# Memory attention divided by token tile in place of by heads, inside a one-core transformer block

## Chip, cores and metric

One core of a Trainium2 chip runs the whole block in one launch. The metric is device time in microseconds (us), median of the runs. Engines: TensorE (PE, with its weight loads as PEld), VectorE (DVE), ScalarE (ACT), GpSimd (POOL) and SyncE (SP), whose queue issues nearly all of the transfers from device memory.

## What is computed

A block on x of 256 tokens by 1024: a mixer (gated delta rule and sparse attention, projected and added to x), then attention over a memory of 256 rows, then a mixture of 32 experts, then a last norm. All is float32. The part that the change touches is the memory attention, with its neighbours:

```python
x = x + mixed @ w_mix_out[l]
x = x + memory_cross_attention(rms_norm(x, xattn_norm_g[l]), rms_norm(mem, mem_norm_g[l]),
                               xattn_w_q[l], xattn_w_kv[l], xattn_w_o[l])
x = x + moe_ffn(rms_norm(x, ffn_norm_g[l]), ...)

def memory_cross_attention(h, m, w_q, w_kv, w_o):   # 4 heads of 128
    q = (h @ w_q).reshape(bsz, seq, XATTN_HEADS, XATTN_DH)
    ...
    s = jnp.einsum('bthd,bmhd->bhtm', q, k).astype(jnp.float32) * (XATTN_DH ** -0.5)
    p = jax.nn.softmax(s, axis=-1)
    o = jnp.einsum('bhtm,bmhd->bthd', p, v).reshape(bsz, seq, XATTN_HEADS * XATTN_DH)
    return (o.astype(h.dtype) @ w_o)
```

## The kernel before

Every engine has its own program, written out by hand, and they are tied together by semaphores that count up; each engine works strictly in the order of its program. Tokens are in two tiles of 128 (t = 0, 1). PSUM has eight banks of 512 float32 columns, PB[0] to PB[7].

Weights of the projections come in chunks of 256 columns through a ring of four slots (`chunks`, `RING`). SP issues chunk n when `proj_done` has reached n - 3, that is when the chunk four places earlier is used up (L432 to L436). `proj_taken` counts the results read out of PSUM, with 2 to begin with. The mix projection has chunks N_MIX to N_MIX + 3, the memory query two chunks (N_XQ, N_XQ + 1), the memory output four (N_XO on). The key and value of the memory are computed much earlier.

The weights of the experts are a stream of 192 units of 2 MB, six for an expert, in nine places. SP issues units 0 to 3 ahead of chunk N_XQ, behind a wait for `mixed` = 4 (L422 to L427), units 4 and 5 ahead of chunk N_XO + 2 (L428), 6 and 7 when `proj_done` says that the output projection is through (L446), unit 8 behind the router's products (`lg_mm`, L449), and each later one when `unit_used` says that the unit nine places earlier is used up (L412).

The order on TensorE from the mixer's end on (L844 to L869): branch products (`chunk_n`), a wait for `mixed` = 4, the mix projection (`into_stream`, L821: for each tile four groups of 256 output columns, with the tokens of the tile as the stationary side), which near its end also transposes the normalised tile 0 (`turn_tile(2, 0)`). Then:

```python
            warm(6, bank=0)
            turn_tile(2, 1)
            pe.wait_ge(s["hT_n"], 12)
            chunk_n(N_XQ, hT)
```

`warm` (L479) multiplies constants and its results are read by no one. `chunk_n` makes queries of two heads for both tiles at once, 32 instructions of 256 columns (a float32 product is two instructions). `scores` (L780) makes one step of scores: before, step 8 has heads 0 and 1, step 9 heads 2 and 3, each for both tiles. VectorE takes the maximum (`maxima`, L1542), ScalarE the exponential with its sum (`exps`, L1222), VectorE divides (`weights`, L1559), TensorE transposes (`turned`, L790), ScalarE copies the transposed weights (`turned`, L1232, `tp_taken`), TensorE multiplies by the values, ScalarE copies the result to `xoT` (`pv_ok`). The two steps follow each other with warm products between (`WARM_STEP`), and the output projection (`into_stream(N_XO, xoT, XH, 3)`) waits for both (`pv_ok` = 6).

VectorE adds the projections to X (`residual`, L1587), scales the rows by the norm (`scale_rows`, L1343, L1332) and writes the transposed tile to `hT` (`norm_out`, L1347, counted by `hT_n`); ScalarE computes the norms (`norm`, L1034). The router, the gather of expert 0 (`gather_mm`) and its first products (`gate_up(0)`) follow on TensorE.

In the trace nearly all products stand at L473 and transposes at L477, ScalarE's activations at L1032, VectorE's helpers at L1329, L1332 and L1335: these are helper lines, so the tiles and times tell them apart.

Of the kernel before, what the change touches and what calls it, by code (L numbers as in the profile page):

```python
# [14 lines left out]
P = 128  # L15
# [21 lines left out]
WARM_FIRST, WARM_STEP = 12, (4, 4)  # L37
# [60 lines left out]
def build(nc, a):  # L98
# [72 lines left out]
    with ctx:  # L171
# [140 lines left out]
        sc_mm sc_read mx_ok ex_ok pn_ok tp_mm tp_taken cs_mm cs_max cs_exp cs_ok ct_mm ct_ok pv_mm pv_ok  # L312
        zsig z_ok mb_ok mixed
# [71 lines left out]
        def memory_step(j):  # L385
            return dict(q=lambda m: xqT[:, 2 * j + m // 2, m % 2 * P:(m % 2 + 1) * P], k=lambda m: xkT[:, 2 * j + m // 2, :],
                        n=TT, S=S2[j], PT=lambda kt: PTx[:, kt, 2 * j:2 * j + 2, :].rearrange("p h (t n) -> p (h t) n", n=P), gate=None)
# [83 lines left out]
        def _(pe):  # L471
# [349 lines left out]
            def into_stream(n0, src, kt, n):  # L821
# [3 lines left out]
                for t in range(TT):  # L825
                    for c in range(4):
                        slot = (n0 + c) % RING
                        w = ring[:, slot, 0:kt * SLOT].rearrange("p (k n) -> p k n", k=kt)
                        if t == 0:
                            pe.wait_ge(ring_in[slot], 16 * ((n0 + c) // RING + 1))  # L830
                        for k in range(kt):
                            last = mm(PB[6 * t + c // 2][:, (c % 2) * SLOT:(c % 2 + 1) * SLOT], src[:, k, t * P:(t + 1) * P], w[:, k, :], k == 0, k == kt - 1)
                        if t == 1:
                            last.then_inc(s["proj_done"], 1)
                        elif c % 2:
                            last.then_inc(s["res_mm"], 1)
                        if t == 1 and c == (1 if kt == KT else 2):
                            turn_tile(n, 0)
# [6 lines left out]
            pe.wait_ge(s["mixed"], 4)  # L845
            into_stream(N_MIX, mixT, KT, 2)
            pe.wait_ge(s["proj_taken"], N_XQ + 2)
            warm(6, bank=0)
            turn_tile(2, 1)
            pe.wait_ge(s["hT_n"], 12)  # L850
            chunk_n(N_XQ, hT)
            pe.wait_ge(s["proj_taken"], N_XQ + 3)
            scores(8)
            chunk_n(N_XQ + 1, hT)
            pe.wait_ge(s["proj_taken"], N_XQ + 4)
            scores(9)
            pe.wait_ge(s["ex_ok"], 9)
            for j in range(2):
                warm(WARM_STEP[j], bank=2)
                turned(8 + j)  # L860
                pe.wait_ge(s["tp_taken"], 9 + j)
                for h in range(2 * j, 2 * j + 2):
                    o = PB[j][:, (h % 2) * SEQ:(h % 2 + 1) * SEQ]
                    for kt in range(TT):
                        last = mm(o, xv[:, kt, h * DH:(h + 1) * DH], PTx[:, kt, h, :], kt == 0, kt == 1)
                last.then_inc(s["pv_mm"], 1)
            warm(2, bank=2)
            pe.wait_ge(s["pv_ok"], 6)
            into_stream(N_XO, xoT, XH, 3)  # L869
# [160 lines left out]
        def _(act):  # L1030
# [228 lines left out]
            for j in range(2):  # L1259
                act.wait_ge(s["proj_done"], N_XQ + j + 1)  # L1260
                fn(flat2(xqT[:, 2 * j:2 * j + 2, :]), PB[(N_XQ + j) % 2]).then_inc(s["proj_taken"], 1)
                exps(8 + j)
            for j in range(2):
                turned(8 + j)
                act.wait_ge(s["pv_mm"], 5 + j)
                fn(flat2(xoT[:, 2 * j:2 * j + 2, :]), PB[j]).then_inc(s["pv_ok"], 1)
# [58 lines left out]
        def _(dve):  # L1325
# [281 lines left out]
            for j in range(2):  # L1607
                maxima(8 + j)
                weights(8 + j)
# [256 lines left out]
```

## Time and profile before

| | us |
|---|---|
| median of 3 runs (lowest to highest) | 1500.62 (1499.58 to 1500.69) |
| profiled execution, its own time | 1501.04 |
| span of the profiled execution | 1499.2 |
| PE busy in the span | 1392.5 (93%) |
| DVE, ACT, POOL busy | 432.3, 212.7, 70.0 |
| data moved | 470.53 MB, 314 GB/s over the span |

The span runs from the first to the last instruction; the time holds what lies around it as well. All other times of the trace are us from the span's start. A busy share is a mean over stages with different limits, so it doesn't say which engine sets the end; the chain of waits does, stage by stage. In rows by line the numbers behind the first bar are busy time and mean ns of one instruction; matmuls are pipelined, so the mean of one is longer than the step from one to the next. A busy time in a timeline row holds the end of the last product, some 0.17 us for TensorE. A bracket in a timeline row is the idle time of the engine ahead of it, and what ended it.

### The profile page before, as it was taken

How to read it: one execution, taken by the hardware profiler on the slowest of the kernel's cores; microseconds unless marked ns; L12 is line 12 of the kernel's file. 1: busy time of each engine (PE TensorE's matmuls, PEld its weight loads, DVE VectorE, ACT ScalarE, POOL GpSimd, SP SyncE). 2: the span in 40 equal slices, each digit the busy share in tenths (PEclk: the TensorE clock that was granted, in tenths of full speed). 3: DMA queues.
4: the chain of work that ended last, by engine and by line, in shares of the span. 5: the costliest groups of instructions: out<-in, count | busy, mean ns of one | idle time of the engine just before them, and what ended most of it. 6: DMA issues, size and time to landing. Idle time of an engine off the chain costs nothing.

```text
span 1499.2 us, 16755 instructions
## 1 busy us (share of the span) xinstructions
PE 1392.5 (93%) x7108; PEld 773.2 (52%) x7108; DVE 432.3 (29%) x858; ACT 212.7 (14%) x441; POOL 70.0 (5%) x69
## 2 busy tenths in 40 slices
PE   8999999998889999999999998988998998989986
PEld 7887988877678774444343333332332332333322
DVE  3544760143331232222212212211221222122113
ACT  3114313222240120000000000000000000000001
POOL 1212100005200000000000000000000000000000
PEclk9999999999999999999999999999999999999998
DMA  7353333363126828999999999999999999999993
GB/s 244 116 159 94 113 120 106 106 219 127 40 82 249 313 89 353 429 428 429 428 428 430 428 429 429 430 427 429 429 429 428 430 429 428 429 428 429 430 429 161
DMA packets 91884, 470.53 MB, mean 314 GB/s; under 512 B 8187, under 2 KB 63828, under 8 KB 67236
## 3 DMA queue, kind: packets, MB, share of 16 engines
q1 hardware_dynamic: 88500, 468.02, 76.6%
q0 software_dynamic: 656, 1.27, 0.3%
q8 instruction: 56, 0.92, 0.2%
q10 hardware_dynamic: 2656, 0.19, 0.1%
q14 instruction: 16, 0.13, 0.0%
HBM read 468.39 MB, written 1.05 MB: 313 GB/s over the span
## 4 chain that ended last, share of the span: by engine, by line
PE 56%; DMA 35%; DVE 6%; ACT 2%; issue 1%; DVEq 0%; ACTq 0%; SPq 0%
PE psum L473 54%; DMA early<-in_w_gate_up 20%; DMA ring<-in_w_gate_up 8%; DMA early<-in_w_down 5%; DVE early L1329 2%; PE psum L477 2%; DVE mb L1454 1%; DMA spare<-in_w_in 1%; ACT big L1032 1%; DVE small L1555 1%; ACT early L1032 0%; DMA early<-in_mem 0%; DVE early L1335 0%; DVE small L1332 0%; DVE small L1329 0%
## 5 line engine op out<-in xcount | busy, mean ns | idle before, releaser
L473 PE MATMUL psum<-early,big 128*64 128x512 f32 (+1 forms) x2096 | 468.3, 591 | 39.6 <-DMA early<-in_w_down 19.8
L473 PEld LDWEIGHTS psum<-early,big 128*64 128x64 f32 (+1 forms) x2096 | 146.1, 138 | 324.8 <-issue 243.7
L473 PE MATMUL psum<-spare,ring 128*128 128x256 f32 x1088 | 249.6, 388 | 5.4 <-ACT early L1032 4.5
L473 PEld LDWEIGHTS psum<-spare,ring 128*128 128x128 f32 x1088 | 208.4, 194 | 37.7 <-ACT early L1032 4.9
L473 PE MATMUL psum<-ring,big 128*64 128x512 f32 (+1 forms) x864 | 194.7, 548 | 14.8 <-DMA ring<-in_w_gate_up 9.2
L1332 DVE TENSOR_SCALAR big<-psum 128x512 f32<-128x512 f32 x64 | 41.2, 686 | 479.4 <-PE psum L473 479.4
L1032 ACT ACTIVATE big<-psum 128x512 f32<-128x512 f32 x108 | 62.6, 596 | 776.2 <-PE psum L473 405.9
L1329 DVE TENSOR_TENSOR X<-X,psum 128x1024 f32<-128x1024 f32 (+1 forms) x72 | 80.8, 1159 | 237.5 <-PE psum L473 237.5
L473 PEld LDWEIGHTS psum<-ring,big 128*64 128x64 f32 (+1 forms) x864 | 81.8, 148 | 112.2 <-issue 77.7
L473 PE MATMUL psum<-big 128*128 128x128 f32 (+1 forms) x768 | 128.1, 395 | 1.4 <-ACT big L1032 1.4
L473 PEld LDWEIGHTS psum<-big 128*128 128x128 f32 (+1 forms) x768 | 83.7, 193 | 54.1 <-issue 52.5
L473 PE MATMUL psum<-spare,big 128*64 128x512 f32 (+1 forms) x352 | 80.1, 586 | 7.4 <-DMA spare<-in_w_down 5.1
L473 PE MATMUL psum<-early,ring 128*128 128x256 f32 x320 | 73.8, 383 | 0.0
L473 PEld LDWEIGHTS psum<-early,ring 128*128 128x128 f32 x320 | 59.9, 192 | 8.1 <-issue 0.5
L473 PEld LDWEIGHTS psum<-spare,big 128*64 128x64 f32 (+1 forms) x352 | 25.8, 139 | 56.3 <-issue 39.4
L473 PE MATMUL psum<-early 128*128 128x128 f32 (+5 forms) x350 | 50.0, 286 | 1.0 <-ACT early L1032 0.6
L473 PEld LDWEIGHTS psum<-early 128*128 128x128 f32 (+3 forms) x350 | 42.0, 177 | 14.8 <-issue 10.9
L1032 ACT ACTIVATE early<-psum 128x512 f32<-128x512 f32 (+8 forms) x56 | 29.4, 536 | 118.4 <-PE psum L473 100.7
L477 PEld LDWEIGHTS psum<-C,big 128*128 128x128 f32 x240 | 29.6, 178 | 28.0 <-issue 26.2
L1032 ACT ACTIVATE big<-big 128x512 f32<-128x512 f32 (+1 forms) x33 | 22.1, 668 | 146.0 <-DVE big L1332 146.0
L477 PE MATMUL psum<-C,big 128*128 128x128 f32 x240 | 37.4, 293 | 1.0 <-DVE big L1332 0.8
L473 PE MATMUL psum<-bspl,big 96*64 96x512 bf16 x192 | 32.6, 391 | 2.9 <-DVE big L1329 1.5
(169 smaller groups left out, 726.9 us busy)
## 6 DMA issues: line engine op xcount, KB each, us to landing
early<-in_w_gate_up SPq DMA_DIRECT2D x86, 2048.0 KB, 38.8
early<-in_w_down SPq DMA_DIRECT2D x43, 2048.0 KB, 40.2
ring<-in_w_gate_up SPq DMA_DIRECT2D x32, 2048.0 KB, 39.1
ring<-in_w_in SPq DMA_DIRECT2D x34, 1024.0 KB, 5.0
spare<-in_w_down SPq DMA_DIRECT2D x11, 2048.0 KB, 39.1
ring<-in_w_down SPq DMA_DIRECT2D x10, 2048.0 KB, 40.2
spare<-in_w_gate_up SPq DMA_DIRECT2D x10, 2048.0 KB, 37.4
ring<-in_xattn_w_kv SPq DMA_DIRECT2D x4, 1024.0 KB, 5.0
```

The source lines that it names most:

```text
L473: return pe.matmul(out, lhsT, rhs, start=start, stop=stop)
L477: return pe.transpose(out, in_, C[0:n, K_ID:K_ID + n])
L1032: return act.activation(out, in_, f, **kw)
L1329: return dve.tensor_tensor(out, a0, a1, op)
L1332: return dve.tensor_scalar(out, a0, s1, s2, op) if op2 is None else dve.tensor_scalar(out, a0, s1, s2, op, op2)
L1454: dve.stream_shuffle(rowB[(j + 1) % 2][:, :, 0:n - 1], Dc[:, :, j + 2:BL], [j + 1] * BL)
L1555: dve.tensor_reduce(smx[:, i % 2, :], dst if i < 8 else src, AX.X, ALU.max)
```

## The change

Memory attention is divided by token tile. The query projection is made for tile 0 (all four heads), then for tile 1, with products of 128 columns; tile 1's transposes stand between the two halves of tile 0's. Step 8 is tile 0, step 9 tile 1. Values of tile 0 are followed by tile 0's half of the output projection; the transposes and values of tile 1 are issued from inside the output projection (`between`). The mix projection waits for `mixed` one count at a time (`ready`). Warm products go from 16 to 4 in this part.

```diff
--- before.py
+++ after.py
@@ -34,7 +34,7 @@
 EPS = 1e-6
 NEG = -1e30
 LIMIT, ALPHA = 7.0, 1.702
-WARM_FIRST, WARM_STEP = 12, (4, 4)
+WARM_FIRST = 12
 BL = 32
 SCALE = DH ** -0.5
 
@@ -310,6 +310,7 @@
         u_mm u_ok w_ok s_mm s_ok ws_mm vn_ok o_mm sqo_ok so_mm lno_ok oa_ok
         blk_ok h1_ok sel_mm s1g_ok w1_act w2_mm w2_ok qcopy rope_mm rope_ok
         sc_mm sc_read mx_ok ex_ok pn_ok tp_mm tp_taken cs_mm cs_max cs_exp cs_ok ct_mm ct_ok pv_mm pv_ok
+        xq_mm xq_ok
         zsig z_ok mb_ok mixed
         lg_mm lg_sub lg_exp lg_ok rk_mm pass_ok prep_ok
         gf_in pg_ok pgd_ok gat_mm xg_ok pgt_mm pgt_ok gu_taken act_g act_s h_ok ht_mm ht_ok y_ok scat acc_ok unit_used
@@ -382,9 +383,10 @@
             return dict(q=lambda h: qr[:, g * REP + h, t * P:(t + 1) * P], k=lambda h: big[:, 20 + 2 * br + g, :],
                         n=t + 1, S=S[i % 2], PT=lambda kt: PT[br][:, kt, :, t * P:(t + 1) * P], gate=gates[:, t, :].rearrange("p (h b) -> p h b", b=3)[:, g * REP:(g + 1) * REP, 1 + br:2 + br])
 
-        def memory_step(j):
-            return dict(q=lambda m: xqT[:, 2 * j + m // 2, m % 2 * P:(m % 2 + 1) * P], k=lambda m: xkT[:, 2 * j + m // 2, :],
-                        n=TT, S=S2[j], PT=lambda kt: PTx[:, kt, 2 * j:2 * j + 2, :].rearrange("p h (t n) -> p (h t) n", n=P), gate=None)
+        def memory_step(t):
+            q = slice(t * P, (t + 1) * P)
+            return dict(q=lambda m: xqT[:, m, q], k=lambda m: xkT[:, m, :],
+                        n=TT, S=S2[t], PT=lambda kt: PTx[:, kt, :, q], gate=None)
         steps = [sparse_step(i) for i in range(8)] + [memory_step(t) for t in range(2)]
         smx, ssum = small[:, 64:72].rearrange("p (a b) -> p a b", a=2), small[:, 72:80].rearrange("p (a b) -> p a b", a=2)
 
@@ -818,17 +820,21 @@
                     if h % 2:
                         last.then_inc(s["pv_mm"], 1)
 
-            def into_stream(n0, src, kt, n):
+            def into_stream(n0, src, kt, n, ready=None, between=None):
 
 
                 pe.wait_ge(s["proj_taken"], n0 + 2)
                 for t in range(TT):
                     for c in range(4):
+                        if between:
+                            between(t, c)
                         slot = (n0 + c) % RING
                         w = ring[:, slot, 0:kt * SLOT].rearrange("p (k n) -> p k n", k=kt)
                         if t == 0:
                             pe.wait_ge(ring_in[slot], 16 * ((n0 + c) // RING + 1))
                         for k in range(kt):
+                            if ready and t == c == 0 and k % 2 == 0:
+                                pe.wait_ge(s[ready], k // 2 + 1)
                             last = mm(PB[6 * t + c // 2][:, (c % 2) * SLOT:(c % 2 + 1) * SLOT], src[:, k, t * P:(t + 1) * P], w[:, k, :], k == 0, k == kt - 1)
                         if t == 1:
                             last.then_inc(s["proj_done"], 1)
@@ -842,31 +848,52 @@
             pe.wait_ge(s["pv_ok"], 4)
             for n in range(N_BB, N_MIX):
                 chunk_n(n, obT)
-            pe.wait_ge(s["mixed"], 4)
-            into_stream(N_MIX, mixT, KT, 2)
+            into_stream(N_MIX, mixT, KT, 2, ready="mixed")
+
+            def memory_q(t):
+                pe.wait_ge(s["hT_n"], 10 + 2 * t)
+                for j in range(2):
+                    n = N_XQ + j
+                    pe.wait_ge(ring_in[n % RING], 16 * (n // RING + 1))
+                    for i in range(2):
+                        if t == 0 and (j, i) == (1, 0):
+                            turn_tile(2, 1)
+                        for k in range(KT):
+                            last = mm(PB[t][:, (2 * j + i) * P:(2 * j + i + 1) * P], rw(n % RING)[:, k, i * P:(i + 1) * P], hT[:, k, t * P:(t + 1) * P], k == 0, k == KT - 1)
+                    if t:
+                        last.then_inc(s["proj_done"], 1)
+                if t == 0:
+                    last.then_inc(s["xq_mm"], 1)
+
+            def memory_pv(t):
+                pe.wait_ge(s["tp_taken"], 9 + t)
+                for h in range(XH):
+                    for kt in range(TT):
+                        last = mm(PB[2 + 2 * t][:, h * P:(h + 1) * P], xv[:, kt, h * DH:(h + 1) * DH], PTx[:, kt, h, t * P:(t + 1) * P], kt == 0, kt == 1)
+                last.then_inc(s["pv_mm"], 1)
+
             pe.wait_ge(s["proj_taken"], N_XQ + 2)
-            warm(6, bank=0)
-            turn_tile(2, 1)
-            pe.wait_ge(s["hT_n"], 12)
-            chunk_n(N_XQ, hT)
-            pe.wait_ge(s["proj_taken"], N_XQ + 3)
+            memory_q(0)
+            memory_q(1)
+            pe.wait_ge(s["xq_ok"], 1)
             scores(8)
-            chunk_n(N_XQ + 1, hT)
-            pe.wait_ge(s["proj_taken"], N_XQ + 4)
+            pe.wait_ge(s["xq_ok"], 2)
             scores(9)
-            pe.wait_ge(s["ex_ok"], 9)
-            for j in range(2):
-                warm(WARM_STEP[j], bank=2)
-                turned(8 + j)
-                pe.wait_ge(s["tp_taken"], 9 + j)
-                for h in range(2 * j, 2 * j + 2):
-                    o = PB[j][:, (h % 2) * SEQ:(h % 2 + 1) * SEQ]
-                    for kt in range(TT):
-                        last = mm(o, xv[:, kt, h * DH:(h + 1) * DH], PTx[:, kt, h, :], kt == 0, kt == 1)
-                last.then_inc(s["pv_mm"], 1)
-            warm(2, bank=2)
-            pe.wait_ge(s["pv_ok"], 6)
-            into_stream(N_XO, xoT, XH, 3)
+            turned(8)
+            warm(2, bank=3)
+            memory_pv(0)
+
+            def second_tile(t, c):
+                if (t, c) == (0, 3):
+                    turned(9)
+                if (t, c) == (1, 0):
+                    memory_pv(1)
+                    warm(1, bank=3)
+                    pe.wait_ge(s["pv_ok"], 6)
+
+            warm(1, bank=3)
+            pe.wait_ge(s["pv_ok"], 5)
+            into_stream(N_XO, xoT, XH, 3, between=second_tile)
 
 
             pe.wait_ge(s["rt_in"], 32)
@@ -1256,14 +1283,19 @@
             norm(2, 0, X, x2n)
             act.wait_ge(s["res_ok"], 1)
             norm(2, 1, X, x2n)
-            for j in range(2):
-                act.wait_ge(s["proj_done"], N_XQ + j + 1)
-                fn(flat2(xqT[:, 2 * j:2 * j + 2, :]), PB[(N_XQ + j) % 2]).then_inc(s["proj_taken"], 1)
-                exps(8 + j)
-            for j in range(2):
-                turned(8 + j)
-                act.wait_ge(s["pv_mm"], 5 + j)
-                fn(flat2(xoT[:, 2 * j:2 * j + 2, :]), PB[j]).then_inc(s["pv_ok"], 1)
+            for t in range(TT):
+                if t:
+                    act.wait_ge(s["proj_done"], N_XQ + 2)
+                else:
+                    act.wait_ge(s["xq_mm"], 1)
+                fn(xqT[:, :, t * P:(t + 1) * P], PB[t].rearrange("p (a b) -> p a b", b=P)).then_inc(s["xq_ok"], 1)
+            act.drain().then_inc(s["proj_taken"], 2)
+            for t in range(TT):
+                exps(8 + t)
+            for t in range(TT):
+                turned(8 + t)
+                act.wait_ge(s["pv_mm"], 5 + t)
+                fn(xoT[:, :, t * P:(t + 1) * P], PB[2 + 2 * t].rearrange("p (a b) -> p a b", b=P)).then_inc(s["pv_ok"], 1)
             act.wait_ge(s["proj_taken"], N_END + 2)
             norm(3, 0, X, x3n)
             act.wait_ge(s["res_ok"], 2)
@@ -1604,9 +1636,10 @@
             residual(N_MIX, 0, 1)
             scale_rows(2, 1, X, x2n)
             norm_out(2, 1, hT)
-            for j in range(2):
-                maxima(8 + j)
-                weights(8 + j)
+            for t in range(TT):
+                maxima(8 + t)
+            for t in range(TT):
+                weights(8 + t)
             dve.memset(lwp[:, :, NE:], 3e38)
             residual(N_XO, 1, 0)
             scale_rows(3, 0, X, x3n)
```

## Rows read from the trace of the kernel before

**Rows 1.** Chain of waits in order of time: start, length, what, in the expert stage.
```profile
775.40 34.88 DMA early<-in_w_gate_up
...
1468.82 6.92 PE psum L473 x24
```

**Rows 2.** Waits of SP's queue: total us, times, longest.
```profile
SPq L414 <- PE psum L473: 849.5, 185, 30.2
```

**Rows 3.** SP's instructions in order of time: start, length, line, what.
```profile
472.19 2.06 SPq L414 DMA_DIRECT2D early<-in_w_gate_up  x4
...
553.72 0.82 SPq L414 DMA_DIRECT2D ring<-in_w_gate_up  x2
...
575.17 0.33 SPq L414 DMA_DIRECT2D early<-in_w_down  x1
```

**Rows 4.** Windows: stretch, length, busy us of each engine, PEclk, DMA share, GB/s.
```profile
571.00:576.00 5.00, 4.91 (x26) 2.19 (x28) 2.19 (x10) 0.00 (x0) 0.00 (x0) 1.00 0.01 3
577.00:1460.00 883.00, 826.49 (x4060) 311.21 (x4058) 197.89 (x356) 63.27 (x107) 0.00 (x0) 1.00 1.01 429
```

**Rows 5.** TensorE in order of time, 470 to 554.
```profile
472.15 20.99 PE L473 MATMUL psum<-ring,big 128*128 128x256 f32 x96 [1.56 <-DVE big L1329]
...
500.75 2.75 PE L473 MATMUL psum<-C 128*128 128x256 f32 x12
504.30 1.09 PE L477 MATMUL psum<-C,big 128*128 128x128 f32 x8 [0.80 <-DVE big L1332]
506.34 7.17 PE L473 MATMUL psum<-spare,ring 128*128 128x256 f32 x32 [0.94 <-DVE spare L1329]
...
523.79 1.99 PE L473 MATMUL psum<-spare,big 128*128 128x256 f32 x8 [0.69 <-ACT big L1032]
525.62 1.89 PE L473 MATMUL psum<-C 128*128 128x256 f32 x8
527.35 1.04 PE L477 MATMUL psum<-C,big 128*128 128x128 f32 x8
530.28 1.99 PE L473 MATMUL psum<-big,spare 128*128 128x256 f32 x8 [1.90 <-ACT big L1032]
...
536.05 1.99 PE L473 MATMUL psum<-big,spare 128*128 128x256 f32 x8 [1.17 <-ACT big L1032]
...
538.75 12.34 PE L473 MATMUL psum<-ring,big 128*128 128x256 f32 x56
...
551.80 1.89 PE L473 MATMUL psum<-ring,big 128*128 128x256 f32 x8
```

**Rows 6.** Transfers: KB, us from issue to landing; first query weights (issued 489.71).
```profile
ring<-in_xattn_w_q SPq DMA_DIRECT2D x1, 1024.0 KB, 9.7
```

**Rows 7.** TensorE by line and form, 500 to 575: the gather of expert 0.
```profile
L473 PE MATMUL psum<-big 128*128 128x128 f32 x32 | 3.9, 281 | 0.0
...
L473 PEld LDWEIGHTS psum<-big 128*128 128x128 f32 x32 | 3.9, 196 | 0.0
```

**Rows 8.** VectorE and ScalarE in order of time: softmax of step 8.
```profile
516.23 1.23 DVE L1555 TENSOR_REDUCE small<-psum 128x4 f32<-128x1024 f32 x1 [9.95 <-PE psum L473]
...
517.74 0.47 ACT L1032 ACTIVATE big<-psum,small 128x256 f32<-128x256 f32 x1 [3.59 <-DVE small L1332]
...
519.96 1.22 DVE L1329 TENSOR_TENSOR big<-big,small 128x1024 f32<-128x1024 f32 x1
```

**Rows 9.** Windows, columns as in rows 4: the granted clock at a fall.
```profile
355.40:358.70 3.30, 0.55 (x3) 0.15 (x1) 2.93 (x7) 0.00 (x0) 2.70 (x3) 1.00 0.74 260
358.90:362.10 3.20, 3.16 (x11) 2.24 (x12) 0.00 (x0) 0.59 (x1) 1.50 (x3) 0.50 0.40 123
...
480.00:1460.00 980.00, 915.19 (x4521) 385.39 (x4521) 224.31 (x428) 79.71 (x149) 0.00 (x0) 1.00 0.96 408
```

**Rows 10.** TensorE in order of time: two idle gaps in the sparse attention.
```profile
358.94 1.03 PE L477 MATMUL psum<-C,early 128*15 128x128 f32 x4 [2.99 <-DVE early L1329]
...
374.38 0.66 PE L477 MATMUL psum<-C,early 128*128 128x128 f32 x4 [3.19 <-DVE early L1329]
```

## The prediction, made before the changed kernel was run

> **What bounds the kernel now.** I first read the chain of waits in order of time, to see which resource ends last in which stretch. From about 775 us on it is made of transfers of expert weights with short pieces of TensorE work between them [rows 1]: the expert stage runs at the pace of the DMA. The reader might conclude that nothing ahead of it matters. So I asked next what starts that stream of transfers. The waits of SP's queue show that the issue of the units (L414) waits for TensorE's products, 849.5 us in 185 waits [rows 2], and SP's instructions in order of time show the place: four units go out at 472.19, two more after the projection weights, the seventh and eighth when the memory attention's last product is done, and the tenth at 575.17, when expert 0 has used up the first unit [rows 3]. In the windows by stretch the DMA engines are empty from 571 to 576 (3 GB/s) and then full for 883 us at 429 GB/s [rows 4]. The end is therefore the moment at which TensorE begins expert 0, plus a stream of fixed length. A microsecond taken out ahead of expert 0 is a microsecond off the end; one taken out behind 577 is nothing. The change lies wholly in the stretch 470 to 554, so I read that stretch instruction by instruction on TensorE [rows 5].
>
> **Sum, step by step** (clock of the trace; TensorE's next start).
>
> 1. Start of the mix projection. Its first product waits 1.56 us behind the last branch product, for two VectorE operations one after the other [rows 5]. It still waits for the first of them (proj_taken), but the second is asked for only at k = 6, 2.6 us later, when it is done. Half the wait goes: -0.78, to 471.4. The weight units behind mixed = 4 go out as before.
>
> 2. From mix to query. Mix products issue until 500.75; then come six warm products, a wait of 0.80 for tile 1's normalised rows, eight transposes, a wait of 0.94, and the first query product at 506.34 [rows 5]: 5.6 us. Now tile 0's query products follow at once, at 499.97, since tile 0 was normalised long before; only the 0.9 us of transposes stays on the path. -4.7. What covers the wait for tile 1: its rows are ready at 504.30 - 0.78 = 503.5, and 32 products of tile 0 last until 503.8. Two things must hold. The first query weights, issued at 489.7 and 9.7 us on the way [rows 6], land at 499.4, 0.6 before they are needed; if not, the step loses what they are late. The second are issued some 3.4 us later and are needed at 504.7; at the same 9.7 they land by 502.9.
>
> 3. Query and scores. The 64 instructions of 256 columns become 128 of 128 columns. Price of one: the 256-column chain runs 32 in 7.17, some 0.22 each [rows 5]. The form 128x128 against 128 columns is in the gather, 32 in 3.9, at most 0.122 with the end of the last one [rows 7]; I take 0.119. So 15.2 for 14.0, +1.2. The two waits of 0.69 for ScalarE's copy fall away (-1.4): tile 0's copy lies under tile 1's products, tile 1's under the scores of tile 0. The sixteen score instructions stay, 3.5 us. TensorE issues its last score product at 499.97 + 15.2 + 0.9 + 3.5 = 519.6, against 525.62 before: -6.0 up to here.
>
> 4. Softmax of tile 0. Before, the first half's softmax lay under the second half's query products; now it lies bare. From the end of a score group to normalised weights it takes the maximum from 516.23, the exponentials from 517.74, the division until 521.18 [rows 8]: 4.95 us. The maxima of tile 1 are now between them on VectorE, but they end near 521.2 and the exponentials of tile 0 at 521.5, so they delay nothing. Tile 0's scores end at 518.0 (519.6, less eight instructions at 0.22, plus 0.17 for the end of the last), so its transposes start at 523.0; 3.4 us of idle TensorE where 1.7 of warm products stood. +1.7, now -4.3.
>
> 5. Up to the output projection. Before, from 527.35 to 538.75 [rows 5]: two rounds of transposes, waits of 1.90 and 1.17, values, and warm products, 11.4 us. Now one round: transposes 1.04, copy 1.17 [rows 5] with the two warm products inside it, sixteen value instructions at 0.119 = 1.9 with 0.17 for the end of the last one, and a copy as long as the 0.69 above with one warm product inside. 5.0 us, to 528.0. -6.4, now -10.7.
>
> 6. Output projection. It carries what was taken out of step 5: tile 1's transposes 0.9, its values 1.9 with 0.17, its copy 0.69, 3.7 in all. Before it took 14.9 with the transposes of the next norm [rows 5]. 528.0 + 18.6 = 546.6 against 553.69: **-7.1**.
>
> What could be late next: the transposes of tile 0 for the router, at 544.0. Their rows need the residual (536.8), then ScalarE, which now copies tile 1's values first (until 538.6), norm and scaling: 541.2, so 2.8 us of slack. On SP the last two output weights wait for query products of tile 1, done at 512.3 and 516.3; they are needed at 531 and later. ScalarE's drain adds the two counts of proj_taken by 517, and the output projection asks for them at 528. These cost nothing. Behind 546.6 the router, the gather and unit ten follow as before, so the shift passes whole to the end.
>
> **The clock.** The windows show TensorE at 1.00 (2.4 GHz) from 480 to 1460 [rows 9], with the warm products in the gaps. It fell to 0.50 (1.2 GHz) in the sparse attention, in 358.9 to 362.1, behind a stretch with 0.55 us of work in it [rows 9] and an idle gap of 2.99; a gap of 3.19 at 374.38 led to none [rows 10]. The new gap of 3.4 us at 519.6 is longer than both and has no warm products in it, so I hold a fall behind it likelier than not, 0.6 to 0.4. Its price: a low stretch like that of [rows 9] over the transposes, two warm products and part of the values. Products take twice as long in it, so 3.2 us costs at most 1.6, of which some 0.2 vanishes in the copy's wait: +1.4. Lower end nothing, upper end a second low stretch. Sum -5.7 with it, -7.1 without.
>
> The profiled execution took 1501.04 for a span of 1499.2; that gives 1495.3. It stands 0.42 above the median of the runs, so for the median 1500.62 - 5.7 = 1494.9.
>
> **Rivals.** *No fall of the clock*: gap of 3.19 with none [rows 10]; 1500.62 - 7.1 = 1493.5. Chance 0.33.
>
> *The clock falls more than once*: at the waits in front of the values, at pv_ok, or in a long low stretch. Against: later gaps are under 1.2 us and as long as gaps that stood at 1.00 between 527 and 538. Two more of 1.6: -2.5, 1498.1, within 0.2%. Chance 0.10.
>
> *The weight load sets the pace of the 128-column products*, the case on the other side. A 128x128 load shows 196 ns [rows 7]; if it ran ahead of a product instead of beneath the one before, 128 query and 32 value instructions would take 0.196 at the least in place of 0.119: 160 x 0.077 = +12.3, net +6.6, 1507.2. It eats the gain from a spacing of 0.155, and is slower by 0.2% from 0.173. Against: the gather has a new 128x128 load for each of its products and the same shapes, and still does 32 in 3.9 [rows 7]. Chance 0.04. The Trainium skill says in TensorE: Matmul & The Clock Gate, Part 3, The mechanism, that a weight load overlaps products in flight only where it takes another row group; by that rule this rival holds, as all 128 rows are used on either side. The gather's rows disagree with it.
>
> *The stream starts by itself*, so that a start of expert 0 that is earlier moves nothing: 1500.6. For: 59% of the span (883 of 1499 us) is full DMA. Against: the empty DMA at 571 to 576 [rows 4]. Chance 0.02.
>
> **How the numbers follow.** Forecast (one fall) 0.50, the rivals 0.33, 0.10, 0.04 and 0.02, unforeseen loss 0.01. A measurement here tells 0.2%, 3 us, from no change. Forecast and no fall are faster by more: 0.83. Repeated falls and the self-starting stream: 0.12 same. Weight load and the unforeseen: 0.05 slower. The range takes in the forecast and the case without a fall, each with 1.1 us for the spread of the runs and for the end of the last copy or semaphore steps that I took from neighbours: 1492.4 below, and up to 1497.6, where a second fall would be half counted. Beyond it lie most of the last three cases and tails, some 0.2.
>
> **What the profile after would show.** Right: the mix products wait some 0.8, not 1.56; query products begin with no warm product before them; 128-column query chain 64 in 7.6; TensorE's longest idle gap some 3.4 us ahead of tile 0's transposes, followed by a window at 0.50; the output projection's first product near 528 and its last near 547 to 548; unit ten issued near 568 to 570. Wrong: a DMA releaser ahead of the first query product; query instructions spaced at 0.19; waits for ScalarE in the output projection above 1 us; an end that does not follow unit ten.

## The result, and the profile after

The changed kernel took 1490.76 us (median of 6 runs, 1489.78 to 1493.21), the kernel before 1499.79 in runs beside it (6 runs, 1498.14 to 1500.69). The ratio is 0.9948, with a 95% interval of 0.9933 to 0.9964: faster by 0.4 to 0.7%, or 5.4 to 10.0 us. The forecast gain of 5.7 us lies inside that interval, but the forecast time, 1494.9 with a range down to 1492.4, was too long by 4.1 us and the range missed.

The profiled execution has a span of 1489.2 us. TensorE in order of time, from the mix projection to the first product of expert 0, answers to [rows 5] (L475 and L479 are now the lines of products and transposes):

```profile
469.31 20.99 PE L475 MATMUL psum<-ring,big 128*128 128x256 f32 x96 [0.78 <-DVE big L1361]
...
497.92 3.74 PE L475 MATMUL psum<-spare,ring 128*128 128x128 f32 x32
501.56 1.06 PE L479 MATMUL psum<-C,big 128*128 128x128 f32 x8
502.46 10.88 PE L475 MATMUL psum<-spare,ring 128*128 128x128 f32 x96
513.18 3.62 PE L475 MATMUL psum<-spare,big 128*128 128x256 f32 x16
520.12 1.26 PE L479 MATMUL psum<-C,big 128*128 128x128 f32 x8 [3.32 <-DVE big L1361]
521.17 1.92 PE L475 MATMUL psum<-C 128*128 128x256 f32 x4
522.88 2.64 PE L475 MATMUL psum<-big,spare 128*128 128x128 f32 x16
...
526.20 5.45 PE L475 MATMUL psum<-ring,big 128*128 128x256 f32 x24 [0.25 <-ACT big L1059]
531.49 1.04 PE L479 MATMUL psum<-C,big 128*128 128x128 f32 x8
...
542.88 1.89 PE L475 MATMUL psum<-ring,big 128*128 128x256 f32 x8
...
552.27 3.34 PE L475 MATMUL psum<-C 128*128 128x256 f32 x8
...
563.75 0.62 PE L475 MATMUL psum<-bspl,big 96*64 96x512 bf16 x4 [1.55 <-DVE big L1361]
```

The steps stand there one by one. The wait ahead of the mix is 0.78, not 1.56. Queries follow the mix with no warm product between, and the transposes of tile 1 stand between two pieces of them. One idle gap of 3.32 us lies ahead of tile 0's transposes. Tile 1's transposes stand inside the output projection. The windows by stretch show what the clock did, with PEclk behind the five engines, as in [rows 4]:

```profile
521.00:524.20 3.20, 3.20 (x13) 2.79 (x12) 0.90 (x2) 1.08 (x2) 0.00 (x0) 0.50 0.00 0
525.00:551.00 26.00, 24.94 (x147) 21.54 (x145) 7.74 (x18) 5.46 (x12) 0.00 (x0) 1.00 0.20 74
551.70:554.90 3.20, 3.20 (x10) 2.73 (x10) 1.18 (x8) 0.88 (x2) 0.00 (x0) 0.50 1.00 430
563.00:568.00 5.00, 4.25 (x22) 1.83 (x24) 2.79 (x12) 0.00 (x0) 0.00 (x0) 1.00 0.01 3
570.00:1450.00 880.00, 823.27 (x4046) 310.53 (x4042) 197.86 (x356) 62.85 (x107) 0.00 (x0) 1.00 1.01 429
```

It fell to 0.50 (1.2 GHz) behind the idle gap, as forecast, and once more in the router, where eight warm instructions took 3.34 us in place of 1.97 (the same instructions of e9, from 550.01). The DMA engines are empty again ahead of the tenth unit and full behind it at the same 429 GB/s. SP's instructions in order of time, for [rows 3]:

```profile
544.80 0.82 SPq L416 DMA_DIRECT2D ring<-in_w_gate_up  x2
...
567.84 0.33 SPq L416 DMA_DIRECT2D early<-in_w_down  x1
```

**Where the 10.0 us between the two spans went.** The end of the last branch product (first mix product less the wait ahead of it) came at 470.59 before and at 468.53 after. The code up to there is the same, so 2.06 us are not the change. From there to the first product of expert 0 it took 100.50 and takes 95.22: 5.28, with two falls of the clock in the stretch where the profile of before has none. The rest, 2.7, lies at the other end. There the trace of before waits 2.74 us for the last unit, at 1468.82, where that of after waits 1.23, and its sixteen products take 4.98 us in place of 3.65, as the clock stands at 0.50 there. TensorE in order of time, before and after:

```profile
1468.82 4.98 PE L473 MATMUL psum<-early,big 128*64 128x512 f32 x16 [2.74 <-DMA early<-in_w_down]
```

```profile
1460.08 3.65 PE L475 MATMUL psum<-early,big 128*64 128x512 f32 x16 [1.23 <-DMA early<-in_w_down]
```

So in these two profiles only about half of what the spans differ by lies in the stretch that the change touches. The experiments therefore go by the stretch itself as well as by the times.

### The profile page after: what moved, and what is told of

It is laid out like the page before. It is cut to its first block, busy times and chain, and to the rows that moved or that the text cites. A ratio compares the mean times of both kernels' runs of the same rounds, so it can differ in the third digit from the quotient of the medians.

```text
span 1489.2 us, 16869 instructions
## 1 busy us (share of the span) xinstructions
PE 1389.4 (93%) x7164; PEld 775.9 (52%) x7164; DVE 430.0 (29%) x858; ACT 212.5 (14%) x441; POOL 69.9 (5%) x69
## 4 chain that ended last, share of the span: by engine, by line
PE 56%; DMA 35%; DVE 6%; ACT 1%; issue 1%; DVEq 0%; ACTq 0%; SPq 0%
PE psum L475 55%; DMA early<-in_w_gate_up 20%; DMA ring<-in_w_gate_up 8%; DMA early<-in_w_down 5%; DVE early L1361 2%; PE psum L479 2%; DVE mb L1486 1%; DMA spare<-in_w_in 1%; DVE small L1587 1%; ACT early L1059 1%; DMA early<-in_mem 0%; DVE early L1367 0%; ACT big L1059 0%; DVE small L1364 0%; DVE small L1361 0%
## 5 line engine op out<-in xcount | busy, mean ns | idle before, releaser
L475 PE MATMUL psum<-early,big 128*64 128x512 f32 (+1 forms) x2096 | 468.0, 591 | 40.7 <-DMA early<-in_w_gate_up 21.6
L475 PEld LDWEIGHTS psum<-early,big 128*64 128x64 f32 (+1 forms) x2096 | 146.8, 138 | 325.1 <-issue 242.6
L475 PE MATMUL psum<-spare,ring 128*128 128x256 f32 (+1 forms) x1152 | 250.8, 377 | 3.4 <-ACT early L1059 3.4
L475 PEld LDWEIGHTS psum<-spare,ring 128*128 128x128 f32 x1152 | 211.8, 195 | 33.7 <-ACT early L1059 3.8
L475 PE MATMUL psum<-ring,big 128*64 128x512 f32 (+1 forms) x864 | 195.2, 548 | 12.9 <-DMA ring<-in_w_gate_up 7.7
L475 PEld LDWEIGHTS psum<-ring,big 128*64 128x64 f32 (+1 forms) x864 | 81.9, 149 | 110.3 <-issue 78.3
L475 PE MATMUL psum<-big 128*128 128x128 f32 (+1 forms) x768 | 128.1, 395 | 1.4 <-ACT big L1059 1.4
L475 PEld LDWEIGHTS psum<-big 128*128 128x128 f32 (+1 forms) x768 | 83.8, 193 | 54.1 <-issue 52.4
L475 PE MATMUL psum<-spare,big 128*64 128x512 f32 (+1 forms) x352 | 79.7, 585 | 5.6 <-DMA spare<-in_w_down 5.1
L475 PE MATMUL psum<-early,ring 128*128 128x256 f32 x320 | 73.8, 383 | 0.0
L475 PEld LDWEIGHTS psum<-early,ring 128*128 128x128 f32 x320 | 59.9, 192 | 7.9 <-issue 0.5
L475 PEld LDWEIGHTS psum<-spare,big 128*64 128x64 f32 (+1 forms) x352 | 26.0, 139 | 53.1 <-issue 40.6
L475 PE MATMUL psum<-early 128*128 128x128 f32 (+5 forms) x350 | 50.0, 287 | 1.0 <-ACT early L1059 0.6
L475 PEld LDWEIGHTS psum<-early 128*128 128x128 f32 (+3 forms) x350 | 42.1, 177 | 14.8 <-issue 10.9
L479 PEld LDWEIGHTS psum<-C,big 128*128 128x128 f32 x240 | 29.5, 178 | 30.5 <-issue 26.2
L479 PE MATMUL psum<-C,big 128*128 128x128 f32 x240 | 37.6, 294 | 3.5 <-DVE big L1361 3.3
L475 PE MATMUL psum<-bspl,big 96*64 96x512 bf16 x192 | 32.6, 391 | 2.9 <-DVE big L1361 1.5
```

The lines of the kernel that those rows point to most:

```text
L475: return pe.matmul(out, lhsT, rhs, start=start, stop=stop)
L479: return pe.transpose(out, in_, C[0:n, K_ID:K_ID + n])
```

## The experiments

One length is the same in every kernel: from the first mix product (mix) to the first product of expert 0 (the first bspl row), by TensorE's rows in order of time. "Falls" are the pieces at 0.50 inside it.

| kernel | mix | expert 0 | length | falls |
|---|---|---|---|---|
| before | 472.15 | 571.09 | 98.94 | none |
| changed | 469.31 | 563.75 | 94.44 | gap, router |
| e1 changed, again | 465.70 | 558.55 | 92.85 | gap |
| e2 before, two warm groups out | 467.37 | 567.79 | 100.42 | values, router |
| e3 output projection in one piece | 469.97 | 563.31 | 93.34 | gap |
| e4 queries of both tiles at once | 466.47 | 566.18 | 99.71 | gap, router |
| e5 gap filled with warm products | 470.94 | 564.31 | 93.37 | router |
| e6 4.4 us more ahead of the gather | 466.75 | 565.51 | 98.76 | gap, router |
| e7 early scores | 469.29 | 558.67 | 89.38 | none |
| e8 stationary side with a step of two | 469.10 | 561.73 | 92.63 | none |
| e9 changed, third time | 467.36 | 560.21 | 92.85 | gap |
| e10 early scores, again | 468.29 | 557.46 | 89.17 | none |
| e11 before, `ready` alone | 468.09 | 567.03 | 98.94 | none |

Lengths with the same falls agree to 0.01 us in two pairs (e1 and e9, before and e11) and to 0.21 in a third (e7 and e10), so differences between them can be read to some 0.2, while the times of one kernel lie some 7 us apart.

What follows the stretch hardly moves with it: from the first product of expert 0 to the end of the span it is 925.3 to 925.6 us in ten of the thirteen profiles. It is longer in before (928.1), e4 (926.8) and e11 (926.6).

### e1 and e9: the changed kernel again

> The changed kernel again, as the reference of its neighbours on one chip. Theory A (the terms of my sum were mis-sized: the query products of 128 columns step at 0.112 us and not 0.119, and the fall of the clock that I booked for certain comes and goes): 7.5 to 9 us faster than before, with the step at 0.111 to 0.112 again. Rival R (the first two profiles lie apart by chance, and the sum of 5.7 us was right): 5 to 6.5 us faster. In the profile, A expects a window at half clock at another place than in the first profile, or none.

> The changed kernel a third time, beside the version with early scores and the kernel before on one chip. From the first mix product to the first product of expert 0 the theory gives 92.9 us without a fall of the clock and some 1.1 to 1.7 more for each fall (before: 98.9). In the time 5.5 to 8 us less than before.

Measured: 1492.26 beside 1499.07 (ratio 0.9960, 0.9946 to 0.9974), and 1489.63 beside 1499.44 (0.9945, 0.9925 to 0.9964). Both profiles have one fall, behind the gap, and none in the router; theory A had expected a fall at another place, or none. The query products step at 0.1117 in each profile (96 in 10.88, less 0.16 for the end of the last one). The first expectation of 7.5 to 9 us was not met in e1: the middle is 6.0, within the 5 to 6.5 of rival R, with an interval of 3.9 to 8.1, so the times alone do not tell a gain of 5.7 from one of 6.9. In e9 the middle is 8.2, just above the 5.5 to 8 expected. The length of 92.9 that I expected there without a fall was measured with one (92.85), so this expectation was 1.1 us too long.

### e2: the warm products of the kernel before left out

```diff
-WARM_FIRST, WARM_STEP = 12, (4, 4)
+WARM_FIRST, WARM_STEP = 12, (0, 0)
```

> The kernel before with the two groups of four warm products in the memory attention left out (they stand on TensorE's path, 1.73 us each by the trace, since the normalised weights were ready). Theory W (much of the gain of the change is only that warm products went off the path): 3.4 us faster than before, or 1 to 2 us with a fall of the clock. Theory A says the same of this part; the rest of the change must then bring 4 to 5 us of its own. If the warm products earn their time, this is not faster at all and shows half clock in 527 to 540.

Measured: ratio 0.9996, 0.9983 to 1.0009, no difference. Of the cases expected the last one came, not faster and with half clock at the values; theory W was wrong, and so was my reading that both groups stood on the path. TensorE in order of time, then two windows:

```profile
520.84 1.04 PE L477 MATMUL psum<-C,big 128*128 128x128 f32 x8
525.50 3.61 PE L473 MATMUL psum<-big,spare 128*128 128x256 f32 x8 [3.62 <-ACT big L1032]
528.95 1.04 PE L477 MATMUL psum<-C,big 128*128 128x128 f32 x8
```

```profile
525.50:528.70 3.20, 3.20 (x8) 2.55 (x9) 0.51 (x2) 0.00 (x0) 0.00 (x0) 0.50 0.00 0
556.20:559.40 3.20, 3.20 (x8) 2.50 (x8) 1.16 (x8) 1.54 (x2) 0.00 (x0) 0.50 1.05 451
```

The transposes came 1.73 us earlier, and the wait behind them grew from 1.90 to 3.62: ScalarE was still at the exponentials of the second step and copies only then. So the first group of warm products was on no path. The second stood on the path by the trace of before (weights divided at 530.77, transposes from 533.84), but here the clock had fallen, and the values took 3.61 in place of 1.99. In step 5 of the prediction I priced the old stretch as a whole, so this error did not enter the sum.

### e3: the output projection in one piece

```diff
+            turned(9)
+            memory_pv(1)
             warm(1, bank=3)
-            pe.wait_ge(s["pv_ok"], 5)
-            into_stream(N_XO, xoT, XH, 3, between=second_tile)
+            pe.wait_ge(s["pv_ok"], 6)
+            into_stream(N_XO, xoT, XH, 3)
```

> The changed kernel with the transposes and values of tile 1 put back ahead of the output projection, so that the projection runs in one piece. If the division of the output projection by tile carries a good part of the gain, this loses 2 to 3 us against the changed kernel. By the trace it hides only one copy of 1.1 us and parts of two others: theory A expects 0.3 to 1.2 us more than the changed kernel, which the times can hardly tell apart; the profile then shows the last product of the output projection 0.3 to 1.2 us later, counted from the first mix product.

TensorE in order of time:

```profile
528.23 2.05 PE L475 MATMUL psum<-big,spare 128*128 128x128 f32 x16 [1.18 <-ACT big L1061]
```

Measured: 93.34 against 92.85 with the same one fall, +0.49; ratio to before 0.9956, 0.9941 to 0.9971. The division of the output projection by tile, the most visible part of the change, is worth half a microsecond: what it hides is one wait of 1.18 for a copy, and it pays with another copy's wait of its own.

### e4: queries of both tiles at once

```diff
-            memory_q(0)
-            memory_q(1)
-            pe.wait_ge(s["xq_ok"], 1)
+            warm(6, bank=0)
+            turn_tile(2, 1)
+            pe.wait_ge(s["hT_n"], 12)
+            chunk_n(N_XQ, hT)
+            chunk_n(N_XQ + 1, hT)
+            pe.wait_ge(s["proj_taken"], N_XQ + 4)
             scores(8)
-            pe.wait_ge(s["xq_ok"], 2)
             scores(9)
```

ScalarE copies chunk by chunk again, as before.

> The changed kernel with the query projection put back to both tiles at once (256 columns, six warm products and the wait for tile 1 ahead of it), scores and all behind it by tile. Theory A: the start of the queries on tile 0 alone is the largest single term: 4.5 to 5.5 us slower than the changed kernel, so 3 to 4 us faster than before. Theory W: the split of the queries brings little, 1 us or less, and this stays within 2 us of the changed kernel.

TensorE in order of time:

```profile
498.62 1.09 PE L479 MATMUL psum<-C,big 128*128 128x128 f32 x8 [0.79 <-DVE big L1362]
500.66 14.08 PE L475 MATMUL psum<-spare,ring 128*128 128x256 f32 x64 [0.94 <-DVE spare L1359]
515.43 3.72 PE L475 MATMUL psum<-spare,big 128*128 128x256 f32 x16 [0.69 <-ACT big L1061]
```

Measured: 99.71 against 94.44 of the changed kernel with the same two falls, +5.27. By the rows 4.7 of it is the early start (the first query product comes 34.19 us behind the first mix product in place of 28.61, less 0.90 for the transposes that the changed kernel has behind it); the wait of 0.69 for the copy of the queries is about the rest. The ratio to before is 0.9987 (0.9973 to 1.0000): 1.9 us are left of the gain, with 0 to 4.0 open, so the 3 to 4 expected are not tested by the times. The query projection by tile is two thirds of the whole change.

### e5: the idle gap filled

```diff
             scores(9)
+            warm(7, bank=1)
             turned(8)
```

> The changed kernel with seven more warm products (3.1 us) in the idle 3.3 us between the last score product and the transposes of tile 0; everything else is the same. If the clock falls there because TensorE stands idle, no window at half clock shows within 5 us behind the gap, the transposes take 1.04 and not 1.2 to 1.6, and the output projection begins 1.1 to 1.5 us earlier, counted from the first mix product (55.5 us against 56.9). If the fall comes from something else (the transposes, or where the program stands), it is still there. In the time 1 to 1.5 us less than the changed kernel, which the runs can hardly tell.

TensorE in order of time, and the windows around the gap:

```profile
518.26 3.19 PE L475 MATMUL psum<-C 128*128 128x256 f32 x14
521.75 1.09 PE L479 MATMUL psum<-C,big 128*128 128x128 f32 x8 [0.30 <-DVE big L1362]
...
526.75 5.45 PE L475 MATMUL psum<-ring,big 128*128 128x256 f32 x24 [0.25 <-ACT big L1060]
```

```profile
514.00:552.50 38.50, 36.83 (x217) 31.82 (x216) 13.36 (x27) 10.90 (x31) 0.00 (x0) 1.00 0.26 91
553.10:556.30 3.20, 3.20 (x12) 2.66 (x10) 0.86 (x6) 1.54 (x2) 0.00 (x0) 0.50 1.03 440
```

The clock stays at 1.00 up to the router, and the output projection begins 55.81 us behind the first mix product; with the fall it is 56.89 (changed) and 56.90 (e1, e9). A fall there costs 1.08 us, just under the 1.1 to 1.5 expected. The gap had a fall behind it in six of the seven profiles in which it stands empty (e8 had none) and in none of the three in which it is filled or gone (e5, e7, e10), so idle time makes a fall likely there. That the warm products removed it in this one profile is likely but not shown, as e8 went without a fall too. The time, 1490.78 (ratio 0.9951, 0.9934 to 0.9968), does not tell it. The Trainium skill, in TensorE: Matmul & The Clock Gate, Part 1, What's actually happening, says that the throttled state is the default and activity releases it. The first window agrees. In the second the clock stands at 0.50 while TensorE is busy for all of the 3.20 us, and e1 and e9 have no fall at the same instructions; what brings the fall in the router is not shown.

### e6: is all of the stretch paid at the end?

```diff
             pe.wait_ge(s["prep_ok"], 1)
-            warm(4, bank=3)
+            warm(14, bank=3)
             gather(0)
```

> The changed kernel with ten more warm products (4.4 us) between the router and the gather of expert 0. Theory A (the end is the start of expert 0 plus a stream of fixed length): all of it comes out at the end, 4.4 us slower than the changed kernel, the tenth unit issued 4.4 us later. Rival (the stream of weights starts by itself and would swallow a later or an earlier start): less than 1 us of it shows at the end.

The length went from 94.44 to 98.76 with the same two falls, +4.32. SP's tenth unit comes 4.09 us behind the first product of expert 0, as in the changed kernel; its row, and the windows around it:

```profile
569.60 0.33 SPq L416 DMA_DIRECT2D early<-in_w_down  x1
```

```profile
564.00:569.00 5.00, 3.49 (x20) 1.56 (x22) 3.48 (x12) 0.00 (x0) 0.00 (x0) 1.00 0.02 3
571.00:1450.00 879.00, 822.34 (x4044) 310.09 (x4042) 197.90 (x356) 62.67 (x106) 0.00 (x0) 1.00 1.01 428
```

From the tenth unit to the first product of the last one it is 892.19 us here and 892.24 in the changed kernel. The median is 1495.3, 4.5 over the first six runs of the changed kernel and 3.0 over those of e1. In the ten profiles named above expert 0 starts anywhere from 557.46 to 567.79, and the way from there to the end stays the same. The rival of a stream that starts by itself falls.

### e8: why the gather's row was too dear

```diff
-rw(n % RING)[:, k, i * P:(i + 1) * P]
+rw(n % RING)[:, k, i:2 * P:2]
```

> The changed kernel with every second column of the query weights as the stationary side (each head gets every second column of its chunk, so other queries are computed; the work is the same). It asks why my row from the gather was dearer than the query products: the gather's stationary side is read with a step of two columns. If that is the cause, 96 query instructions in one piece take 11.2 to 11.5 us (0.117 to 0.119 a step) and not 10.9; if not, they stay at 10.9.

TensorE in order of time, and its weight loads by line and form:

```profile
502.52 11.47 PE L475 MATMUL psum<-spare,ring 128*128 128x128 f32 x96
...
520.77 1.09 PE L479 MATMUL psum<-C,big 128*128 128x128 f32 x8 [3.32 <-DVE big L1361]
...
525.78 5.45 PE L475 MATMUL psum<-ring,big 128*128 128x256 f32 x24 [0.25 <-ACT big L1059]
```

```profile
L475 PEld LDWEIGHTS psum<-spare,ring 128*128 128x128 f32 x128 | 15.2, 196 | 0.3 <-issue 0.3
```

96 query instructions take 11.47, a step of 0.118, against 10.88 and 0.1117 with columns side by side. The load's mean is 196 ns, as in [rows 7], against this row of the changed kernel:

```profile
L475 PEld LDWEIGHTS psum<-spare,ring 128*128 128x128 f32 x128 | 14.5, 192 | 0.1
```

The gather reads its stationary side with a step of two (`x_rows`), and that was the difference. e8 has no fall, and its length is the prediction's sum put to the test with the price that I took: 98.94 - 7.1 + 0.78 (the wait ahead of the mix lies outside the length) = 92.62, measured 92.63. That is closer than the parts, as 0.1 us of it is a late start of the queries (below).

### e11: one part alone

```diff
-            pe.wait_ge(s["mixed"], 4)
-            into_stream(N_MIX, mixT, KT, 2)
+            into_stream(N_MIX, mixT, KT, 2, ready="mixed")
```

(with the waits inside `into_stream`, as in the change)

> The kernel before with one part of the change alone: the mix projection asks for the four mixed tiles one by one. By step 1 of the sum the wait ahead of the first mix product goes from 1.56 to 0.78 us, and nothing else moves; in the time 0.8 us, too little for the runs to tell (they would call it the same).

Measured: ratio 0.9996, 0.9984 to 1.0009; the wait ahead of the first mix product is 0.78, the length behind it 98.94 as before.

### e7 and e10: a version that beats both

```diff
                     if t:
                         last.then_inc(s["proj_done"], 1)
+                        if j == 0:
+                            pe.wait_ge(s["xq_ok"], 1)
+                            scores(8)
...
-            pe.wait_ge(s["xq_ok"], 1)
-            scores(8)
+            warm(1, bank=7)
             pe.wait_ge(s["xq_ok"], 2)
             scores(9)
```

ScalarE and VectorE take the tiles in turn: exponentials of tile 0 ahead of the copy of tile 1's queries, copies of tile 0's transposes ahead of the exponentials of tile 1, maxima and division of tile 0 ahead of those of tile 1.

> The changed kernel with the scores of tile 0 moved up into the query products of tile 1, and the maxima, exponentials and copies put in the order of the tiles. By the terms of the sum the softmax of tile 0 then lies under products again: the idle 3.3 us goes to under 1 us, no fall of the clock follows, and the output projection begins 3.5 to 5 us earlier than in the changed kernel (52 to 53.5 us behind the first mix product). If instead ScalarE or VectorE bound this part, less than 2 us of it is left.

> The version with early scores once more. If its gain over the changed kernel is in the stretch, it shows again 89.4 us from the first mix product to the first product of expert 0 when no fall of the clock lies in it, and a time 2.5 to 5 us under the changed kernel of the same call, 9 to 12 us under the kernel before. If the first look was only a run without falls, less than 1.5 us is left.

TensorE in order of time in e10, and its window:

```profile
508.58 1.89 PE L475 MATMUL psum<-spare,big 128*128 128x256 f32 x8
510.31 3.73 PE L475 MATMUL psum<-spare,ring 128*128 128x128 f32 x32
...
514.73 1.99 PE L475 MATMUL psum<-spare,big 128*128 128x256 f32 x8 [0.25 <-ACT big L1061]
516.56 1.04 PE L479 MATMUL psum<-C,big 128*128 128x128 f32 x8
...
521.51 5.45 PE L475 MATMUL psum<-ring,big 128*128 128x256 f32 x24 [0.25 <-ACT big L1061]
```

```profile
495.00:562.00 67.00, 63.83 (x424) 55.51 (x424) 22.96 (x66) 14.68 (x38) 0.00 (x0) 1.00 0.54 210
```

The idle 3.3 us are gone, no fall lies in the stretch, and the output projection begins 53.22 us behind the first mix product (53.43 in e7) against 56.90. The times are 1487.61 (ratio to before 0.9942, 0.9922 to 0.9962) and 1485.49 (0.9913, 0.9894 to 0.9933), the latter 4.1 under the changed kernel in runs beside it (e9), and 13.0 under before by the ratio, more than the 9 to 12 expected. Of the 0.21 us between the two lengths all is in e7's first query product, which waited for its weights.

## Why the prediction missed, step by step

*The mechanism was right.* The end follows the start of expert 0 (e6, and the 925.3 to 925.6 us behind it in ten profiles), and the change acts by shortening the stretch ahead of it.

*Steps 1, 2, 4, 5 and 6 held.* The half wait is 0.78 (e11). The first query product comes 28.61 us behind the first mix product, as the mix issues, with 0.90 for the transposes. Its margin was thinner than the 0.6 of the sum: the first query weights took 10.6 us and not 9.7, and in e8 and e7, with 11.0 and 11.1, the first product came 0.1 and 0.2 late. The idle gap is 3.32 for 3.4. From the transposes to the output projection it is 5.01 without a fall (e8) for 5.0. From the output projection's first product to the router's first it is 18.50 for 18.6.

*Step 3 failed in a size*: "at most 0.122 with the end of the last one; I take 0.119". The query products step at 0.1117, and from the first of them to the first score product it is 15.26 with the 0.90 of the transposes in it; so the 128 cost 14.4 and not 15.2, and the term is +0.4 instead of +1.2. The row was near in shape but not in the way its stationary side is read (e8). The terms listed up to step 3 also add up to -5.7, while the sum went on from -6.0, by the clock of the trace: each of the two copy waits that went holds 0.17 us of product end besides its 0.69. The trace bears out the -6.0. Without a fall the changed kernel has 92.85 - 1.08 = 91.77, and the gain of the stretch is 98.94 - 91.77 + 0.78 = 7.95, not 7.1.

*The clock.* One fall behind the gap was likelier than not, as forecast. It costs 1.08, not 1.4, as more of it vanishes in the copy's wait than I took (some 0.5 us, not 0.2, by the rows of e1 and e8). Fall and all, the stretch gains 6.9 (e1, e9), or 5.3 where a second one lies in the router (changed). That second fall costs 1.59 us (94.44 against 92.85), and that the 5.3 of the first profile lies near the forecast 5.7 is luck: 1.2 us that step 3 and the price of the fall had too dear, against a fall that the forecast did not have. I had put the rival of more falls at the waits of the memory attention; they came in the router.

*The weight-load rival fell.* A step of 0.1117 with a load of 192 ns for each product leaves no room for a load ahead of its product. The rule on row groups from the Trainium skill (TensorE: Matmul & The Clock Gate, Part 3, The mechanism), taken alone, would give 0.19 at the least here, an estimate from that load; the rows of the changed kernel contradict it, and they decide. The same section also lets a load run ahead into a background weight buffer, and the rows agree with that.

*The base and the range failed.* "1.1 us for the spread of the runs" came from three runs of 1499.58 to 1500.69. The kernel before took 1494.80 to 1501.74 in the 24 runs beside e1 to e4, and its medians in later runs were 1499.07, 1499.49 and 1499.44; 1500.62 was a high start. Of the 4.1 us by which the time was too long, 0.8 is this base against the six runs of the result, 0.8 is step 3 and 0.3 the price of the fall. The other 2.2 are no more than the interval of the ratio leaves open (5.4 to 10.0 us). The stretch's 6.9 us lie within the intervals of the result, of e1 (3.9 to 8.1) and of e9 (5.4 to 11.2); 5.3, as in the first profile, lies in that of e1 alone. Fewer falls elsewhere by chance do not explain it: the six runs have a granted clock of 0.988 to 0.991, mean 0.9892, and those of e1 0.988 to 0.992, mean 0.9890. A candidate is the end of the stream, where the kernel before took 928.1 us from expert 0 on, and its variants e2 and e11 925.3 and 926.6, against 925.5 in each of the three profiles of the changed kernel. Where the 2.2 us went stays open.

## What to carry to other kernels

A stage that is bound by the DMA still ends later or earlier with whatever starts its stream, so look for the moment at which the engines go from empty to full. When work is split by tile, ask which part starts earlier: here the queries by tile bring 5.3 us, 4.7 of it by their early start, and the split output projection 0.5, and the softmax that the split laid bare was worth another 3.5 to 3.7, the fall of the clock behind it included, once the scores moved up. Measure between two marks of the same trace when the stretch is a hundredth of the time, and take the price of an instruction from a row that reads its operands in the same way.

## What the runs showed of the hardware beyond that

The same instructions, from the program's start to the first mix product, took 465.70 to 472.15 us in thirteen profiles. Part of it is falls of the clock at other places. In the profile before, TensorE stands at 0.50 from 212.2 to 218.6, and in that of e4 at 1.00 throughout 25 to 350, by the windows:

```profile
212.20:218.60 6.40, 6.22 (x74) 5.32 (x75) 0.12 (x1) 1.18 (x2) 3.63 (x6) 0.50 0.01 3
```

```profile
25.00:350.00 325.00, 317.98 (x1858) 268.28 (x1857) 147.50 (x342) 81.75 (x165) 41.26 (x37) 1.00 0.42 132
```

Where the clock falls differs from run to run of one program, and the times go with it: of the 24 runs of the kernel before beside e1 to e4, the six with a granted clock of 0.992 or more took 1494.80 to 1497.04, and the thirteen with 0.990 or less 1498.88 to 1501.74. So falls spread the times by more than many a change is worth. And reading the stationary side with a step of two columns makes a chain of 128-column float32 products some 5% longer (0.118 against 0.1117 us a step).
